# The feed-forward block by Strassen's block products

## What was changed

The two projections are cut into eight phases, one for each projection of each hidden group. In each phase both operands (1024 x 1024) are cut into blocks of 512 x 512, two by two, and the four block outputs come from seven block products instead of eight. A block product is called a turn; it is made of four products, one for each 128 output features, with 12 matmuls each (224 products, each from one 128 x 512 weight tile). The turns come in the order P1, P2, P5, P6, P7, P3, P4, and some go on adding in the bank of an earlier turn.

The weight sums (16 tiles of 128 x 512 in each phase) are made by VectorE in float32 before the split. The four sums of the data operand are made by VectorE too; for the hidden features once in each group, for the block's input once. The input's seven operands are stored with hi and lo in device memory in the first phase and loaded again in the later first projections. The rests of the operands go to GpSimd and VectorE in turn. ScalarE copies banks out so that VectorE can add the next turn's bank to the copy, and the ReLU then works on the sum. Weight tiles run through a ring of eight. The modulation weights come in 48 pieces of 512 columns. The next projection's input is made and its squares added while the last phase runs.

```diff
+TAIL_HALVES = [2] * (2 * KT) + [1] * (2 * KT + 20)
+
+
+PHASES, TURNS, PAIRS = 2 * FF_GROUPS, 7, 4
+PER_PHASE = TURNS * PAIRS
+MP = PHASES * PER_PHASE
+RING, HI_LEAD, SUM_LEAD, OP_HI_LEAD, OP_LO_LEAD = 8, 5, 6, 6, 4
...
+    def weights_raw(self, s):
+        _, i, o = where(s)
+        if i == P1:
+            return self.a11(o)
+        if i == P2:
+            return self.a12(o)
+        if i == P4:
+            return self.a22(o)
+        return self.s2(o) if i == P6 else self.ring_raw(s)
...
+def where(s):
+    return s // PER_PHASE, s % PER_PHASE // PAIRS, s % PAIRS
...
+def is_split(f):
+    return f == 0 or f % 2 == 1
+
...
+            def reload_lo(i):
+                sp.wait_ge(mlp.stored[i], 32)
+                sp.dma_start(mlp.whole(OP_UP[i]), m.d["mlp_lo"][i]).then_inc(mlp.stored[i], 16)
+
+            def reload_hi(f, i):
+                sp.dma_start(mlp.whole(OP_HI[(TURNS * f + i) % 3]), m.d["mlp_hi"][i]).then_inc(mlp.hi_loaded[(TURNS * f + i) % 3], 16)
...
-            for n in range(W0, M0):
+            for n in range(W0, P0):
                 full(n, GH_T, GL_T, gated_ready if n == W0 else None)
-            for g in range(FF_GROUPS):
-                for q in range(KT):
-                    n = M0 + g * G + q
-                    if g == 0 and q == 0:
-                        st.half_product(pe, n, 0, 0, NH_T, NL_T, taken, 2 * n - 3, tiles_ready(n_lo, 0))
...
+            def mlp_product(s):
+                f, i, o = where(s)
+                wait_bank(f, i, o)
+                pe.wait_ge(mlp.w_lo, s + 1)
+                out = mlp.bank2(o) if i in (P2, P5, P3) else mlp.bank1(o)
+                for k in range(4):
+                    w = slice(k * P, (k + 1) * P)
+                    if o == 0:
+                        wait_operand(f, i, k)
+                    first, onto = i in (P1, P2, P5) and k == 0, i not in (P1, P2, P5)
+                    nc.tensor.matmul(out, mlp.ring_hi(s)[:, w], mlp.hi(f, i, k), start=first, stop=False, skip_group_check=onto)
+                    nc.tensor.matmul(out, mlp.ring_hi(s)[:, w], mlp.lo(f, i, k), start=False, stop=False, skip_group_check=onto)
+                    last = nc.tensor.matmul(out, mlp.ring_lo(s)[:, w], mlp.hi(f, i, k), start=False, stop=(k == 3), skip_group_check=onto)
+                last.then_inc(mlp.products, 1)
...
+            def keep_bank(f, i, o):
+                act.wait_ge(mlp.products, PER_PHASE * f + PAIRS * (i + 1) if i == P1 else PER_PHASE * f + PAIRS * i + o + 1)
...
+                nc.scalar.copy(to, bank).then_inc(mlp.copied, 1)
...
+            def weights_lo(s):
+                f, i, o = where(s)
+                pool.wait_ge(mlp.w_hi, mlp.w_hi_0 + s + 1)
...
+                nc.gpsimd.tensor_tensor(mlp.ring_lo(s), mlp.weights_raw(s), mlp.ring_hi(s).bitcast(F32), ALU.subtract
+                                        ).then_inc(mlp.w_lo, 1)
...
+            def operand_lo(t):
+                f, i, o = where(t)
+                if not is_split(f) or o % 2:
+                    return
...
+                nc.gpsimd.tensor_tensor(mlp.lo(f, i, o), mlp.raw(f, i, o), mlp.hi(f, i, o).bitcast(F32), ALU.subtract
+                                        ).then_inc(mlp.op_lo[0], 1)
...
+            def add_second_square(e):
...
+                    nc.gpsimd.tensor_tensor(S1[hf], S1[hf], sq[hf], ALU.add).then_inc(x2_added, 1)
...
+            def rest_of_second_input(r):
+                k, hf = X2_REST_ORDER[r]
...
+                nc.vector.scalar_tensor_tensor(m.rounded(*lo), m.chunk(TX + k, half(hf)), m.par("norm_ple", k),
+                                               m.rounded(*hi).bitcast(F32), ALU.mult, ALU.subtract).then_inc(n2_lo, 1)
...
+            def operand_lo(t):
+                f, i, o = where(t)
+                if not is_split(f) or o % 2 == 0:
+                    return
...
+                nc.vector.tensor_tensor(mlp.lo(f, i, o), mlp.raw(f, i, o), mlp.hi(f, i, o).bitcast(F32), ALU.subtract
+                                        ).then_inc(mlp.op_lo[1], 1)
+
+            def sum_weights(s):
...
+                if i == P5:
+                    nc.vector.tensor_tensor(mlp.ring_raw(s), mlp.a21(o), mlp.a22(o), ALU.add).then_inc(mlp.summed, 1)
...
+                    nc.vector.tensor_tensor(mlp.s2(o), mlp.ring_raw(s), mlp.a11(o), ALU.subtract).then_inc(mlp.summed, 1)
+                elif i == P7:
+                    nc.vector.tensor_tensor(mlp.ring_raw(s), mlp.a11(o), mlp.a21(o), ALU.subtract).then_inc(mlp.summed, 1)
+                elif i == P3:
+                    dve.wait_ge(mlp.summed, sums_made(f, P6, o))
+                    nc.vector.tensor_tensor(mlp.ring_raw(s), mlp.a12(o), mlp.s2(o), ALU.subtract).then_inc(mlp.summed, 1)
...
+            def take_hidden(s):
...
+                dve.wait_ge(mlp.products, s + 1)
+                if i == P2:
+                    h = mlp.raw(1, P1, o)
+                    dve.wait_ge(mlp.copied, mlp.copied_0 + copies_made(f, P1, o))
+                    nc.vector.tensor_tensor(h, mlp.bank2(o), h, ALU.add).then_inc(mlp.taken, 1)
...
+                    dve.wait_ge(mlp.taken, t + o + 1)
+                    nc.vector.scalar_tensor_tensor(h, h, 0.0, R[0], ALU.max, ALU.mult).then_inc(mlp.relu, 1)
...
+                elif i == P4:
...
+                    nc.vector.scalar_tensor_tensor(mlp.raw(1, P2, o), mlp.bank1(o), 0.0, R[0], ALU.max, ALU.mult).then_inc(mlp.taken, 1)
+
...
+            def take_output(s):
+                f, i, o = where(s)
...
+                nc.vector.tensor_tensor(x, mlp.bank2(o) if i in (P2, P5, P3) else mlp.bank1(o), x, ALU.add).then_inc(mlp.taken, 1)
+
+            def sum_hidden(f, o):
...
+                dve.wait_ge(mlp.squared, mlp.squared_0 + a + 8 + o + 1)
+                nc.vector.tensor_tensor(t1, mlp.c12(o), b11, ALU.subtract).then_inc(mlp.h_summed, 1)
+                nc.vector.tensor_tensor(t3, mlp.c22(o), mlp.c12(o), ALU.subtract).then_inc(mlp.h_summed, 1)
+                dve.wait_ge(mlp.h_summed, mlp.h_summed_0 + a + 3 * o + 1)
+                nc.vector.tensor_tensor(t2, mlp.c22(o), t1, ALU.subtract).then_inc(mlp.h_summed, 1)
...
```

More of the change, by code:

```diff
@@ L31 @@
 SLOTS = 4
-ADA_COLS = 768
+ADA_COLS = 512
 RP = 4
@@ L334, in tile_product, with half_product_at @@
         return nc.tensor.matmul(out, m.lo4[:, s, w], m.rounded(hi + k, half(hf)), start=False, stop=(k == KT - 1))
+    def half_product_at(self, pe, n, bank, hi_at, lo_at, ready=None):
+        m, nc, s = self.m, self.nc, n % SLOTS
+        out = m.ps[:, bank, :]
+        pe.wait_ge(self.lo_ready, n + 1)
+        for k in range(KT):
+            w = slice(k * P, (k + 1) * P)
+            if ready is not None:
+                ready(k)
+            nc.tensor.matmul(out, m.hi4[:, s, w], hi_at(k), start=(k == 0), stop=False)
+            nc.tensor.matmul(out, m.hi4[:, s, w], lo_at(k), start=False, stop=False)
+            last = nc.tensor.matmul(out, m.lo4[:, s, w], hi_at(k), start=False, stop=(k == KT - 1))
+        last.then_inc(self.products, 1)
     def half_product(self, pe, n, bank, hf, hi, lo, taken, before, ready=None):
@@ new lines, with quarter, __init__, raw @@
+OP_UP = (B11, B21, T1, T2, T3, B22, T4)
+OP_DOWN = (B11, B21, T1, T2, T3, C22_RAW, B22)
+def quarter(c, k):
+    return c + k // 2, half(k % 2)
+class Mlp:
+    def __init__(self, nc, m, x_loaded):
+        S = new_semaphore(nc)
+        self.nc, self.m = nc, m
+        self.products = S("mlp_products")
+        self.low_loaded, self.top_loaded = x_loaded[0:PAIRS], x_loaded[PAIRS:2 * PAIRS]
+        self.summed, self.w_lo = S("mlp_weights_summed"), S("mlp_weights_lo")
+        self.x_summed, self.taken = S("mlp_x_summed"), S("mlp_bank_taken")
+        self.stored = [S(f"mlp_operand_moved{i}") for i in range(TURNS)]
+        self.hi_loaded = [S(f"mlp_operand_hi_loaded{q}") for q in range(3)]
+    def raw(self, f, i, o):
+        return self.m.chunk(*quarter((OP_DOWN if f % 2 else OP_UP)[i], o))
+    def lo(self, f, i, o):
+        return self.m.rounded(*quarter((OP_DOWN if f % 2 else OP_UP)[i], o))
+    def hi(self, f, i, o):
+        return self.m.rounded(*quarter(OP_HI[(TURNS * f + i) % 3], o))
+    def whole(self, c):
+        return self.m.rounded(c, n=2).bitcast(F32)
+    def ring_hi(self, s):
+        j = s % RING
+        return self.m.hi4[:, j, 0:HALF] if j < SLOTS else self.m.rounded(RING_HIGH + j - SLOTS, half(0))
+    def ring_lo(self, s):
+        j = s % RING
+        return self.m.hi4[:, j, HALF:2 * HALF] if j < SLOTS else self.m.rounded(RING_HIGH + j - SLOTS, half(1))
+    def ring_raw(self, s):
+        j = s % RING
+        return self.m.wbuf[:, SLOTS + j, HALF:2 * HALF] if j < SLOTS else self.m.chunk(RING_HIGH + j - SLOTS, half(1))
+    def a11(self, o):
+        return self.m.raw4[:, o, 0:HALF]
+    def a12(self, o):
+        return self.m.raw4[:, o, HALF:2 * HALF]
+    def a21(self, o):
+        return self.m.chunk(U1_RAW + o, half(0))
+    def a22(self, o):
+        return self.m.chunk(U1_RAW + o, half(1))
```

(244 more changed lines are left out.)

338 lines of the change are left out of this document (231 added, 107 removed).

## The computation

```python
SEQ, D_MODEL, D_FF = 1024, 1024, 4096

def sqrelu_mlp(xn, w1, w2):
    return jnp.square(jax.nn.relu(xn @ w1)) @ w2
...
        h = h + mix
        h = h + sqrelu_mlp(rmsnorm(h, norm_mlp[i]), mlp_w1[i], mlp_w2[i])
        gate = jax.nn.sigmoid((rmsnorm(h, norm_ple[i]) @ ple_gate_w[i] + ple_gate_b[i]).astype(jnp.float32))
```

## Where the time went without the edit

| What | us |
|---|---|
| time, median of 3 | 2528.9 |
| profiled execution's span | 2520.5 |
| TensorE busy | 2431.6 (96% of the span) |
| VectorE busy | 1338.6 (53%) |
| GpSimd busy | 984.6 (39%) |
| ScalarE busy | 849.9 (34%) |
| first and last load of the feed-forward weights issued at | 472.4 and 1165.3 |

### One profiled run, no edit

The page is one execution under the profiler, slowest core; times in us unless marked ns, Lnnn a source line. Parts: engine busy times, 40 slices in busy tenths (PEclk is TensorE's granted clock), DMA queues, the critical chain, the costliest instruction groups (busy, mean ns, idle before and its releaser), DMA issues. The chain is left out here.

```text
span 2520.5 us, 41053 instructions
## 1 busy us (share of the span) xinstructions
PE 2431.6 (96%) x17413; PEld 1969.7 (78%) x17413; DVE 1338.6 (53%) x2078; ACT 849.9 (34%) x1375; POOL 984.6 (39%) x524
## 2 busy tenths in 40 slices
PE   7998999999999999999999989999999998898998
PEld 6887878888888888888887747787786667886886
DVE  6113543253253221122468389999998764556842
ACT  4214553321111121123453266444443662223231
POOL 3221424443243242244565316465462202231774
PEclk9999999999999999999999999999999999999999
DMA  4112413122222211111323412342243101013423
GB/s 147 43 44 90 128 34 110 49 82 86 76 88 88 76 50 42 50 44 49 109 71 123 142 37 85 101 135 84 103 138 147 35 18 62 21 38 109 169 81 112
DMA packets 82085, 207.68 MB, mean 82 GB/s; under 512 B 8392, under 2 KB 21744, under 8 KB 81904
## 3 DMA queue, kind: packets, MB, share of 16 engines
q1 hardware_dynamic: 74992, 192.48, 23.5%
q10 hardware_dynamic: 6912, 12.59, 1.4%
HBM read 170.81 MB, written 35.27 MB: 82 GB/s over the span
## 5 line engine op out<-in xcount | busy, mean ns | idle before, releaser
L332 PE MATMUL ps<-region_rounded,weights_hi_by_slot 128*128 128x512 f32 x2432 | 961.2, 395 | 18.5 <-DVE region_rounded L640 13.2
L334 PE MATMUL ps<-region_rounded,weights_lo_in_place 128*128 128x512 f32 x2432 | 948.1, 390 | 0.0
L333 PE MATMUL ps<-region_rounded,weights_hi_by_slot 128*128 128x512 f32 x2432 | 947.6, 390 | 0.0
L326 POOL TENSOR_TENSOR weights_lo_in_place<-wbuf,weights_hi_by_slot 128x1024 fp32r<-128x1024 f32 x194 | 484.4, 2500 | 667.3 <-ACT weights_hi_by_slot L322 667.0
L332 PEld LDWEIGHTS ps<-region_rounded,weights_hi_by_slot 128*128 128x128 f32 x2432 | 457.4, 188 | 121.5 <-issue 25.3
L333 PEld LDWEIGHTS ps<-region_rounded,weights_hi_by_slot 128*128 128x128 f32 x2432 | 457.6, 188 | 95.5 <-issue 3.6
L334 PEld LDWEIGHTS ps<-region_rounded,weights_lo_in_place 128*128 128x128 f32 x2432 | 457.1, 188 | 95.9
L322 ACT CAST weights_hi_by_slot<-wbuf 128x1024 fp32r<-128x1024 f32 x194 | 201.8, 1043 | 372.5 <-DMA wbuf<-w_mlp 216.3
L2169 DVE MAX8 gcols<-region 128x8 f32<-128x384 f32 (+5 forms) x192 | 171.6, 894 | 6.6
L2171 DVE MATCH_REPLACE8 region<-gcols,region 128x384 f32<-128x384 f32 (+5 forms) x192 | 168.1, 876 | 0.0
L1459 POOL TENSOR_TENSOR region_rounded<-region,region_rounded 128x512 fp32r<-128x512 f32 x64 | 83.0, 1297 | 215.0 <-DVE region_rounded L1612 215.0
(11 more groups left out here) (368 smaller groups left out, 3423.2 us busy)
## 6 DMA issues: line engine op xcount, KB each, us to landing
wbuf<-w_mlp SPq DMA_DIRECT2D x64, 512.0 KB, 3.7
wbuf<-w_hn SPq DMA_DIRECT2D x37, 512.0 KB, 4.1
wbuf<-w_in SPq DMA_DIRECT2D x25, 512.0 KB, 3.7
region<-xT SPq DMA_DIRECT2D x24, 512.0 KB, 6.3
xtra<-w_ada SPq DMA_DIRECT2D x32, 384.0 KB, 4.3
scratch_hn_out<-tmp ACTq DMA_DIRECT2D x48, 256.0 KB, 4.1
region<-scratch_hn_out SPq DMA_DIRECT2D x24, 512.0 KB, 5.9
wbuf<-w_att SPq DMA_DIRECT2D x20, 512.0 KB, 3.7
```

The costliest lines, as they stand in the source:

```text
L326: self.nc.gpsimd.tensor_tensor(self.m.lo4[:, n % SLOTS, :], self.m.raw4[:, n % SLOTS, :], self.m.hi4[:, n % SLOTS, :].bitcast(F32), ALU.su ...
L332: nc.tensor.matmul(out, m.hi4[:, s, w], m.rounded(hi + k, half(hf)), start=(k == 0), stop=False)
L333: nc.tensor.matmul(out, m.hi4[:, s, w], m.rounded(lo + k, half(hf)), start=False, stop=False)
L334: return nc.tensor.matmul(out, m.lo4[:, s, w], m.rounded(hi + k, half(hf)), start=False, stop=(k == KT - 1))
```

## Timing with the edit

Run time went down by 1.0%.

The kernel after takes 2504.15 us, the median of 4 runs, against 2529.57 us before: a ratio of 0.990 with a 95% interval of 0.9886 to 0.9914, 25 us less. The gain of 1% is clear of the noise, but under the 2% from which a difference is called faster here, and less than half of the forecast 55 us. The profiled execution's span is 2502.0 us.

The account below looks back on a forecast made before the run. The prediction took TensorE's matmuls to set the pace in the feed-forward block: 2529 us, less 87 of removed matmuls, plus 28 of TensorE waits and 4 of hand-over, gives 2474 us, range 2443 to 2518.

Parts of the forecast that it names:

- the forecast 55 us: Whole kernel: the predicted saving, from 2529 us before to 2474 us after; chance of faster 0.87.
- The matmuls: Feed-forward block, TensorE: 3072 matmuls become 2688; 384 fewer at 0.227 us each take 87 us off the path.
- The mechanism: Block: a VectorE operation on SBUF beside a GpSimd subtraction waits for its end, stretched from 0.42 to 1.29 us.
- that term: Block: TensorE's waits because VectorE and GpSimd take turns on SBUF, counted as 28 us in the likeliest case.
- 28 us of waits: Block, TensorE: the part counted as waits out of some 70 us too much under strict turns.
- the ring's lead: Block, weight tiles: the ring holds five products ahead, 14 us, which was to absorb part of the lateness.
- the strict sum: Each phase, VectorE and GpSimd in strict turns: about 98, 83, at most 76, or 105 us, against TensorE's 76.
- the cut one: Eight phases: the strict turns' excess of some 70 us reduced to 28 us, for overlap and the ring's lead.
- The forecast's own prices: Each phase: GpSimd rests at 1.30 us each; 38 to 64 VectorE operations on two SBUF operands at about 0.75 us.
- The hand-over: From the block's end to the next projection: its last inputs come late, costing 4 us.
- 2529 - 87 + 32: Whole kernel: time before, less 87 us of matmuls, plus 28 us of waits and 4 us of hand-over: 2474 us.
- The forecast way to a slower kernel: Eight phases: VectorE's bank reads also take turns with GpSimd; about 800 us for 696, kernel 2630; slower had chance 0.10.

## Review

### Why the prediction was wrong

The main cause of the measured outcome: the change took 87 us of matmuls away, and VectorE's waiting for GpSimd gave most of it back. The kernel after has VectorE make the sums of the block products and half of the rests (the lo parts) of the data operand, while GpSimd makes the weights' rests and the other half. VectorE's operations on two SBUF operands do not run beside GpSimd's: the 232 that began while a GpSimd operation ran ended, by their middle half, 0.55 us behind its end, where one alone takes 0.68 us. So VectorE delivered operand rests late, and TensorE waited for them. With GpSimd's weight rests cut from 512 to 8 columns, and VectorE's work unchanged, the kernel took 2459.4 us (ratio to before 0.9716) where the change itself gave 2504.2 (0.990), and TensorE's waits in the block fell from 32.6 to 4.3 us.

- **The matmuls.** The forecast took 384 matmuls of 0.227 us, 87 us, from the path. That held: with GpSimd's weight rests and its additions of squares both cut to 8 columns the kernel was 82 us faster than before.
- **The mechanism.** The forecast read from one cast, stretched from 0.42 to 1.29 us beside a GpSimd subtraction, that VectorE's SBUF operations and GpSimd would take turns. That held too, and both sides pay: VectorE's operand rests went from 0.68 us alone to 1.30 us on average, GpSimd's subtractions from 1.30 to 1.50 us and more. The Trainium skill's page "SBUF — State Buffer", section "Who interferes with whom", states that the port pair which the two engines share is an exclusive lock, and that a VectorE instruction with two SBUF inputs contends there with a GpSimd instruction that reads SBUF; the trace agrees, with VectorE operations of 1.75 us beside GpSimd ones and of 0.68 us alone.
- **The step that failed: the size of that term.** With the two engines' SBUF operations taken as one queue in strict turns, a phase's work came out longer than TensorE's by some 70 us in all, and the forecast cut this to 28 us of waits, since part of each operation overlaps and the ring of weight tiles holds a lead of 14 us. The block lost 49.7 us: 32.6 us of waits, close to the 28 in part by luck, since the ring's lead did nothing for the operand rests that TensorE waited for, and 17.1 us of slow starts behind them, which the forecast had at nothing. Most of these stand at TensorE's lower clock (11.5 us in distances above 0.4 us): behind waits of 2.4 to 5.3 us the matmuls started 0.43 us apart instead of 0.227. The page "TensorE: Matmul & The Clock Gate" of the Trainium skill, section "What's actually happening", gives the two levels, 1.2 GHz behind idle time and 2.4 GHz when busy; the trace agrees, with a granted clock of 0.83 from 590 to 610 us behind a wait of 5.3 us. With the weight rests narrow the waits and the slow starts went together (4.3 and 2.9 us left), and no stretch of the block was granted less than 1.00.
- **Phase by phase** the strict sum was nearer than the cut one: it gave 98 us for the first phase (measured 97.8), 83 for one with operand rests (79.1, 86.8, 86.8), at most 76 for one without (77.1), and 105 for the last, which took 91.2. That nearness is partly luck. The forecast's own prices, 42 GpSimd operations of 1.30 us and its highest count of VectorE's, 64 at 0.75, give 103 us for the first phase and not 98; the last counted 16 additions of squares, of which the kernel makes 14, three of them behind the block; and the measured lengths hold slow starts that the sum does not have. In the two phases of 86.8 us VectorE was not busy throughout (55.8 of 73.4 us from 774.6 us on): the excess is two waits at the beginning, 2.56 and 3.45 us in the first of them, and the slow starts behind them. The turns cost something where they bunch, at the beginning of a second projection, where sums of the hidden features, the operand rests made from them and GpSimd's share fall together; the ring of weights gives no lead there, as the late tile is an operand, not a weight.
- **The hand-over.** The forecast had 4 us for it, for late inputs of the next projection; it cost 9.5 us, and not for that reason. The next projection's first weights were rounded by ScalarE behind a square that waited for GpSimd's additions of earlier squares. With these additions cut to 8 columns, and nothing else changed, the wait of 5.0 us went, the stretch from the block's end to the attention weights became 8.0 us shorter, and the kernel took 2498.1 us (0.9862).

The sum therefore was 2529 - 87 + 32, and should have been about 2529 - 87 + 59 = 2501; the kernel after took 2504.2 us. The gain is 1%; where only 2% and more counts as faster, the outcome is "the same", to which the forecast gave a chance of 0.03. The forecast way to a slower kernel, VectorE's bank reads taking turns with GpSimd as well, did not come: 112 of them took 684 ns on average, and none over 692, where they took 688 to 690 before.

### What to carry to other kernels

Before work is moved from TensorE to VectorE and GpSimd, add up the two engines' SBUF operations as one queue, stage by stage, and ask where they bunch; a busy share of each engine by itself says that both fit. Price a wait of TensorE with the lower clock behind it: here 32.6 us of waits brought 17.1 us of slow starts, most of them at that clock. And look at what stands in an engine's order ahead of the next stage's first operand: two late additions held back the next projection by 5.0 us.

### What the runs showed of the hardware

Two engines lengthen each other. Where VectorE and GpSimd both had work on SBUF without a pause, an operation of 0.68 us and one of 1.29 us each took about 1.75 us, so that the pair went through one of each in that time; a VectorE operation that began beside a GpSimd one ended 0.55 us behind it. The bank reads of VectorE, with one operand in PSUM, kept their 0.68 us beside the same subtractions. From 830 to 850 us loads and stores ran at 413 GB/s with TensorE at its full pace, 90 matmuls in 20 us.
